# Delta recurrence with a state decayed beforehand, the value copies and products reordered, and separate signals for state and output

**Profiler page.** The page is one execution under the profiler, slowest core; times in us unless marked ns, Lnnn a source line. Parts: engine busy times, 40 slices in busy tenths (PEclk is TensorE's granted clock), DMA queues, the critical chain, the costliest instruction groups (busy, mean ns, idle before and its releaser), DMA issues. The chain is left out here.

```text
span 3728.8 us, 65430 instructions
## 1 busy us (share of the span) xinstructions
PE 3569.3 (96%) x26469; PEld 3391.2 (91%) x26469; DVE 2406.3 (65%) x4675; ACT 1418.8 (38%) x2888; POOL 6.0 (0%) x10
## 2 busy tenths in 40 slices
PE   5899999999999999999988999899999999999799
PEld 3899999999999999999978999799999999999799
DVE  4477887778887777877764322466666666666422
ACT  4334444444444444444432222233433333343322
POOL 0000000000000000000000000000000000000000
PEclk8999999999999999999999999899999999999899
DMA  3344433343423343423354543233233333332443
GB/s 113 99 102 99 97 85 85 81 104 95 101 78 84 88 100 96 99 83 85 83 151 128 161 123 117 75 107 93 82 110 91 91 105 91 97 103 71 133 127 97
DMA packets 699489, 373.78 MB, mean 100 GB/s; under 512 B 125107, under 2 KB 667174, under 8 KB 698630
## 3 DMA queue, kind: packets, MB, share of 16 engines
q1 hardware_dynamic: 604726, 293.09, 30.4%
q10 hardware_dynamic: 94464, 76.50, 6.6%
HBM read 309.39 MB, written 60.14 MB: 99 GB/s over the span
## 5 line engine op out<-in xcount | busy, mean ns | idle before, releaser
L879 PE MATMUL main<-xh,w_hi 128*128 128x280 f32 x3264 | 764.1, 315 | 27.2 <-DVE w_lo L1129 17.3
L879 PE MATMUL main<-xh,w_lo 128*128 128x280 f32 x3264 | 687.4, 292 | 0.0
L879 PE MATMUL main<-xl,w_hi 128*128 128x280 f32 x3264 | 686.1, 292 | 0.0
L879 PEld LDWEIGHTS main<-xh,w_hi 128*128 128x128 f32 x3264 | 520.8, 190 | 42.8 <-DVE w_lo L1129 21.6
L879 PEld LDWEIGHTS main<-xh,w_lo 128*128 128x128 f32 x3264 | 520.3, 189 | 0.0
L879 PEld LDWEIGHTS main<-xl,w_hi 128*128 128x128 f32 x3264 | 517.8, 189 | 0.0
L1872 PE MATMUL b_main<-xh,b_w_hi 128*128 128x272 f32 (+1 forms) x2048 | 457.3, 305 | 0.0
L1872 PE MATMUL b_main<-xh,b_w_lo 128*128 128x272 f32 (+1 forms) x2048 | 428.0, 290 | 0.0
L1872 PE MATMUL b_main<-xl,b_w_hi 128*128 128x272 f32 (+1 forms) x2048 | 426.9, 290 | 0.0
L1872 PEld LDWEIGHTS b_main<-xh,b_w_hi 128*128 128x128 f32 x2048 | 323.6, 189 | 14.3 <-issue 0.2
L1872 PEld LDWEIGHTS b_main<-xh,b_w_lo 128*128 128x128 f32 x2048 | 324.6, 189 | 0.0
(11 more groups left out here) (298 smaller groups left out, 6189.5 us busy)
## 6 DMA issues: line engine op xcount, KB each, us to landing
w_raw<-in_a_w_in SPq DMA_DIRECT2D x192, 512.0 KB, 4.4
b_w_raw<-in_kv_w SPq DMA_DIRECT2D x64, 512.0 KB, 4.1
b_w_raw<-in_b_w_in SPq DMA_DIRECT2D x64, 512.0 KB, 4.2
a_w_raw<-in_a_w_out SPq DMA_DIRECT2D x52, 512.0 KB, 4.1
y_w_raw<-in_b_w_out SPq DMA_DIRECT2D x32, 512.0 KB, 4.0
M<-MT SPq DMA_DIRECT2D x16, 640.0 KB, 3.7
TT<-XT SPq DMA_DIRECT2D x16, 640.0 KB, 4.8
o<-ot ACTq DMA_DIRECT2D x16, 560.0 KB, 4.9
```

Of the source, the lines that this page charges most:

```text
L879: m = nc.tensor.matmul(main[2 * (t % 2) + h][:, 0:HALF], hi[:, n % SPLIT_RING, k, :], x[:, KSUB * (n % 2) + k, h * HALF:(h + 1) * HALF], s ...
```

**Old kernel.**

| what | us |
|---|---|
| median of two runs | 3730.07 (3728.07 to 3732.07) |
| profiled execution, its own time | 3730.66 |
| its span in the profile | 3728.8 |
| TensorE busy, matmuls | 3569.3 (96%) |
| TensorE busy, weight loads | 3391.2 (91%) |
| VectorE busy | 2406.3 (65%) |
| ScalarE busy | 1418.8 (38%) |

**Computes.**

```python
def step(S, inp):
    qc, kc, vc, gc, bc = inp
    ...
    G = jnp.cumsum(gc, axis=-1)
    decay = jnp.exp(jnp.where(incl, G[..., :, None] - G[..., None, :], -jnp.inf))
    kk = jnp.einsum('bhik,bhjk->bhij', kc, kc)
    m = jnp.where(strict, bc[..., :, None] * kk * decay, 0.0)
    ...
    u, w = sol[..., :DV], sol[..., DV:]
    v_new = u - jnp.einsum('bhck,bhkv->bhcv', w, S)
    qk = jnp.einsum('bhik,bhjk->bhij', qc, kc) * decay
    o = (jnp.einsum('bhck,bhkv->bhcv', qc * jnp.exp(G)[..., None], S)
         + jnp.einsum('bhij,bhjv->bhiv', qk, v_new))
    g_last = G[..., -1]
    S = (S * jnp.exp(g_last)[..., None, None]
         + jnp.einsum('bhck,bhcv->bhkv', kc * jnp.exp(g_last[..., None] - G)[..., None], v_new))
    return S, o
```

**Change tried.** In `seq3` TensorE now does the product with `vnd` first, into another part of the bank F[0] and with a signal of its own, and the product with QK second, into the bank F[1]. ScalarE makes the two `vnd` copies first and `vn` after them, and has a new step in `seq1` that writes S times its decay to a new tile `Sf`. VectorE makes S by one addition of `Sf` and the product, for both heads, and signals it; then it makes `on`, with another signal. The diff, without the lines that only declare signals:

```diff
+        Sf = sb("Sf", [P, 2, HD])
...
@@ tensor, seq1
                         elif not (turn.fixed and p == 1):
                             wait(pe, s_made.after(turn, SAMP, ago=1))
+                            wait(pe, oq_made.after(turn, SAMP, ago=1))
@@ tensor, seq2
                         wait(pe, tt_spread.after(turn, c // 5))
+                        wait(pe, on_made.after(turn, c - 1) if c else None if turn.fixed and p == 1 else on_made.after(turn, SAMP, ago=1))
                         nc.tensor.matmul(F[1][:, 0:HD], TT[:, c, :], Rr[:, :], start=True, stop=True
                                          ).then_inc(vn_sum.sem, 1)
@@ tensor, seq3
-                        wait(pe, oq_made.after(turn, c))
-                        wait(pe, vn_made.after(turn, c, n=1))
-                        nc.tensor.matmul(F[0][:, 0:HD], QK[:, c, :], vn[:, :], start=True, stop=True)
                         if c == 0:
                             wait(pe, kc_made.after(turn, 2))
+                        wait(pe, oq_made.after(turn, c))
+                        wait(pe, vnd_made.after(turn, c))
+                        nc.tensor.matmul(F[0][:, 2 * HD:4 * HD], kc[:, c, :], vnd[:].rearrange("p h v -> p (h v)"),
+                                         start=True, stop=True).then_inc(kv_sum.sem, 1)
                         wait(pe, vn_made.after(turn, c))
-                        nc.tensor.matmul(F[0][:, HD:3 * HD], kc[:, c, :], vnd[:].rearrange("p h v -> p (h v)"),
-                                         start=True, stop=True).then_inc(os_sum.sem, 1)
+                        nc.tensor.matmul(F[1][:, HD:2 * HD], QK[:, c, :], vn[:, :], start=True, stop=True).then_inc(os_sum.sem, 1)
@@ scalar
+                    elif what == "seq1":
+                        c, = a
+                        i = 1 if c == SAMP else 0
+                        if c == 0:
+                            wait(act, tables.after(turn))
+                            wait(act, s_zero.after(turn))
+                        elif c == SAMP:
+                            wait(act, s_in.after(turn))
+                            wait(act, s_made.after(turn, c - 1))
+                        else:
+                            wait(act, s_made.after(turn, c - 1))
+                        for h in range(2):
+                            m = nc.scalar.activation(Sf[:, h], S[:, i, h], ACT.Copy, scale=ptab[:, 50 + 10 * h + c:51 + 10 * h + c])
+                        m.then_inc(s_faded.sem, 1)
                     elif what == "seq2":
                         c, = a
                         wait(act, vn_sum.after(turn, c))
                         wait(act, os_sum.after(turn, c, back=1))
-                        nc.scalar.activation(vn[:], F[1][:, 0:HD], ACT.Copy).then_inc(vn_made.sem, 1)
                         for h in range(2):
                             r = slice(64 * h, 64 * h + 64)
                             m = nc.scalar.activation(vnd[r, h], F[1][r, 0:HD], ACT.Copy)
-                        m.then_inc(vn_made.sem, 1)
+                        m.then_inc(vnd_made.sem, 1)
+                        nc.scalar.activation(vn[:], F[1][:, 0:HD], ACT.Copy).then_inc(vn_made.sem, 1)
                     elif what == "square_o":
                         c, = a
-                        wait(act, s_made.after(turn, c))
+                        wait(act, on_made.after(turn, c))
@@ vector, tab
                             wait(dve, s_out.after(turn, ago=1))
+                            wait(dve, s_faded.after(turn, SAMP, ago=1))
@@ vector, seq1
                         if c:
-                            wait(dve, s_made.after(turn, c - 1))
+                            wait(dve, on_made.after(turn, c - 1))
@@ vector, seq3
+                        wait(dve, kv_sum.after(turn, c))
+                        wait(dve, s_faded.after(turn, c))
+                        i = 1 if c == SAMP else 0
+                        nc.vector.tensor_tensor(S[:, i].rearrange("p h v -> p (h v)"), Sf[:].rearrange("p h v -> p (h v)"),
+                                                F[0][:, 2 * HD:4 * HD], ALU.add).then_inc(s_made.sem, 1)
                         wait(dve, os_sum.after(turn, c))
                         wait(dve, oq_made.after(turn, c))
                         if c == 0 and again:
                             wait(dve, o_turned.after(turn, 2, ago=1))
-                        i = 1 if c == SAMP else 0
-                        for h in range(2):
-                            m = nc.vector.scalar_tensor_tensor(out=S[:, i, h], in0=S[:, i, h],
-                                                               scalar=ptab[:, 50 + 10 * h + c:51 + 10 * h + c],
-                                                               in1=F[0][:, HD * (1 + h):HD * (2 + h)],
-                                                               op0=ALU.mult, op1=ALU.add)
-                        nc.vector.tensor_tensor(on[:, c], oq[:], F[0][:, 0:HD], ALU.add).then_inc(s_made.sem, 1)
+                        nc.vector.tensor_tensor(on[:, c], oq[:], F[1][:, HD:2 * HD], ALU.add).then_inc(on_made.sem, 1)
```

More of the change, by code:

```diff
@@ L747, in delta_layer @@
         ks_sum, r_made, oq_made = signal("ks_sum", "seq1"), signal("r_made", "seq1"), signal("oq_made", "seq1")
-        vn_sum, vn_made = signal("vn_sum", "seq2"), signal("vn_made", "seq2", 2)
-        os_sum, s_made = signal("os_sum", "seq3"), signal("s_made", "seq3")
+        vn_sum, vnd_made, vn_made = signal("vn_sum", "seq2"), signal("vnd_made", "seq2"), signal("vn_made", "seq2")
+        kv_sum, os_sum = signal("kv_sum", "seq3"), signal("os_sum", "seq3")
+        s_faded, s_made, on_made = signal("s_faded", "seq1"), signal("s_made", "seq3"), signal("on_made", "seq3")
         o_summed = signal("o_summed", "square_o")
```

**Estimate beforehand.** TensorE was taken to set the time, so only waits left on it could be regained: 30 us at S, less 8 us and 6 us, gave 16 us and 3714 us, in a range of 3694 to 3738 us.

**After the run.** Change in run time: +1.0%.

The changed kernel takes 3767.56 us as the median of 11 runs (3756.84 to 3824.21), the kernel before 3731.47 us; the ratio is 1.010, with a 95% interval of 1.0064 to 1.0135. It is slower by about 36 us. The forecast was 3714 us, faster by 16 us.

The account below looks back on a forecast made before the run.

Parts of the forecast that it names:

- the 8 us: ScalarE's queue and `seq3`: cost set for two more copies a unit and the wait for two `vnd` copies, 8 us.
- another 6 us: Waits on TensorE: part of the 30 us gain taken as moved to a later wait, 6 us.
- The rival: ScalarE holds back `vnd` and weight split 0.5 us in half the units: 40 us, about 3745 us; no own chance given.
- The delay of the weight split: ScalarE: added copies and their in-order wait for S also hold back the weight split, within the rival's 40 us.
- the latency mostly hides behind projection steps: Recurrence on TensorE: a shorter one gives back only the small waits it leaves there.
- The gain at S: Weight load ahead of the first product with S: most of 25.5 us idle removed, about 30 us over 16 turns.
- the 969 ns ahead of the signal: VectorE before the change: two S operations and the output ahead of S's signal, 344 + 344 + 281 ns.
- The estimate of the state's addition: VectorE: one addition of 256 columns makes S, estimated at 400 ns.
- the unchanged wait for Rr: Load of `seq2`: its 23.1 us wait, released by Rr, stays because that VectorE work is not touched.

**Why the prediction was wrong.**

The main cause of the loss is where the decay copies stand in ScalarE's queue. ScalarE works through its list in order. The two copies that decay the state, 0.69 us together, wait there for the state of the unit before; whatever stands behind them waits too, and the copies of the new values, for which TensorE stands still, are behind them. With everything as changed but without these copies (VectorE decays the state again) the kernel took 3725.0 us instead of 3767.6, and the projection stage 1896.1 us instead of 1934.7. With the same copies moved behind the value copies of their unit the stage took 1901.2 us. So of the 38.6 us that the copies cost, 33.5 us are their place and 5.1 us the rest. The Trainium skill's "Perfetto Trace Analysis", in the section "Tensor Engine Instruction (MATMUL, LD_WEIGHTS)", names ScalarE and VectorE strict first-in, first-out; the trace agrees, since ScalarE stood idle for 0.22 us until the state came, and tanh and table load, which need no state, start behind the copies.

The loss of stage has three parts. The separate signals, with which VectorE made the output ahead of the state, gain 8.2 us (1900.9 to 1892.7). The new order of values and products loses 3.4 us (1892.7 to 1896.1). The decay copies lose 38.6 us (to 1934.7). As steps of one chain these add up to 33.8 us of themselves; that the parts hardly act on each other is shown by the copies put on the old order, where they cost 1931.2 - 1892.7 = 38.5 us.

The step that failed was the 8 us set for the added ScalarE work and for the wait for two copies instead of one; another 6 us stood for waits that move. No row stood behind the 8 us. The prediction did say that the copies stand ahead of `vnd`, but it priced them as load on an engine that is busy for less than half of the stage. What counts is what stands behind them: they cost 38.6 us of stage. The wait for two copies was priced too low as well: with the decay copies left out, the new order cost TensorE 19.1 us around the products of `seq3`.

The rival had the right place, values held back by half a microsecond in half of the units, 40 us and 3745 us; it was left outside the range. Measured, TensorE waited for the values 45 times in 160 units, but for 0.88 us each, 39.8 us against 6.9 us before. That the rival's 40 us meet these 39.8 us is luck, since both of its factors were off. The delay of the weight split that it also had hardly came: the projection waited 19.7 us for the low part of the weights, and 17.3 us before.

What neither the sum nor the rival had is the clock. Once a turn, in unit 5, two steps of the recurrence follow each other without a projection step between, so TensorE waits out what ScalarE has left to do there. That wait went from 0.46 us to 1.57 us, and behind it the granted clock fell to 1.2 GHz for some 3 us in eight of 15 turns; such a turn lasts 115.9 us and not 114.2. With the decay copies of this one unit moved, one tenth of them, the stage was 25.2 us shorter, about half of it wait and half clock, and the kernel took 3739.75 us. The prediction said that the latency mostly hides behind projection steps; the list of places shows that in this unit there is none.

The gain at S, for which the change was made, came nearly as forecast. The prediction took the idle time of the weight loads ahead of S, some 30 us when scaled (26.2 us over the whole run), as time lost, less the 6 us that move. With the separate signals and the new order, but without the decay copies, that idle time fell to 2.5 us, and the starts of the matmuls show 95.1 - 70.7 = 24.4 us less for the products with S: 8.4 us by the signals, 16.0 us by the order. The loss at `seq3` took most of it back, so that this kernel's stage was only 4.8 us shorter than before. The idle time of the matmul row at S, 7.3 us before, shows less than a third of it. The Trainium skill's "Perfetto Trace Analysis", in the same section, says that the ends of TensorE's rows are estimated and not observed; the trace agrees, since the starts moved by more than that row had idle.

The added work was estimated too low as well: a decay copy takes 393 ns and not the 275 ns of `vn`, so ScalarE gained 110 us and not 88. The Trainium skill's "ScalarE: Activation LUTs", in the section "What ACT_TABLE_LOAD costs", gives an activation with one pointer operand per partition as about 280 ns + 0.833 ns per column, by which 128 columns would take an estimated 387 ns; the trace agrees. VectorE lost 26 us of busy time and not 46, and the 969 ns ahead of the signal were a sum of single times that overlap: in unit 4 of before the two state operations and the output take 0.80 us together (1057.88 to 1058.68 us). The estimate of the state's addition (400 ns, measured 422) and the unchanged wait for Rr were right.

Why the clock fell in some turns and not in others behind the same 1.57 us wait was not tested.

**What to carry to other kernels.**

Work that goes to a half-idle engine is priced by what stands behind it in that engine's list, above all when it has to wait for something itself: put it behind the step that the bottleneck engine is waiting for. Before a chain is made shorter, look for the places where the bottleneck engine has nothing between two steps of it; here a delay of ScalarE was paid there in full. Read what a wait costs TensorE from the starts of its matmuls: here they gave 24.4 us at S, near the 26.2 us of idle weight loads, where the matmul row had 7.3 us of idle time. And price both ends of a new order: this one gained 16.0 us at one step and lost 19.1 us at another.

**What the runs showed of the hardware.**

A single wait of 1.57 us, behind 2 us in which TensorE was fully busy (1072 to 1074 us) and a wait of 0.50 us ahead of these, was followed by a granted clock of 0.50 in the stretch from 1078 to 1080 us, and four products that take 1.24 us at full clock took 2.34 us. The same pair of waits, 0.49 and 1.57 us, in other turns left the clock at 1.00. Waits of up to 0.74 us and 1.25 us, in the kernels with the copies of one or of all units moved, never lowered it in the turns. The Trainium skill's "TensorE: Matmul & The Clock Gate", in the section "What's actually happening", names 1.2 and 2.4 GHz as the two levels; 0.50 and 1.00 in these rows agree with it.
